# Spatial gating with tokens on partitions: wide products, a vector bias and turns in place of 32 small products

## The diff under test

The gating products now have the masked spatial weight as the stationary operand and the values of a head over all four chunks as 256 moving columns, so that tokens lie on partitions. The bias, loaded as one column per head, is added by the vector engine as it copies the result to SBUF; eight turns bring it back to features on partitions in the same banks, where the gate is multiplied as before. The value products of the attention are issued between the products and the turns. The pooling products run over the chunks first and the two 64-partition halves second.

```diff
-        b_sp = sb("b_sp", [1, SGH, P])
+        b_sp = sb("b_sp", [P, SGH])
...
+        gated = acc[:].rearrange("p a (j h d) -> p (a j) h d", j=2, h=SGH)
...
-                sp.dma_start(b_sp[:], dram("b_spatial", l)).then_inc(d_mid, 16)
...
+                    sp.dma_start(b_sp[:], dram("b_spatial", l).rearrange("o h t -> t (o h)")).then_inc(d_mid, 16)
...
                 for m in range(2):
                     dve.wait_ge(s_mixed, m + 1)
+                    dve.tensor_tensor(gated[:, :, 2 * m:2 * m + 2, :].rearrange("p j h d -> p h j d"),
+                                      bank[m][:].rearrange("p (h j d) -> p h j d", h=2, j=TJ),
+                                      b_sp[:, 2 * m:2 * m + 2].unsqueeze(2).unsqueeze(3).to_broadcast([P, 2, TJ, 64]), ALU.add).then_inc(s_biased, 1)
+                for m in range(2):
+                    dve.wait_ge(s_sgT, m + 1)
                     dve.wait_ge(s_u, 2)
                     dve.tensor_tensor(mixT[:, 2 + m, :], mixT[:, 2 + m, :], bank[m][:], ALU.mult).then_inc(s_sg, 1)
...
                 for m in range(2):
                     if m == 1:
                         pe.wait_ge(s_kpe, 1)
-                    for gg in range(2):
-                        g = 2 * m + gg
-                        for j in range(TJ):
+                    for j in range(TJ):
+                        for gg in range(2):
+                            g = 2 * m + gg
                             dst = bank[2 + m][64 * gg:64 * gg + 64, j * P:j * P + P]
...
-                pe.wait_ge(s_norm, 1)
-                for j in range(TJ):
-                    pe.wait_ge(s_vg, TJ)
-                    wait(pe, s_vatte, j - 1)
-                    pe.matmul(bank[4 + j % 2][:], latent[:, 2, j * P:j * P + P], w_ukv[:, :, NOPE:], start=True, stop=True).then_inc(s_vatt, 1)
-
                 pe.wait_ge(s_vn, 2 * TJ)
                 pe.wait_ge(s_wsTe, 1)
                 pe.wait_ge(s_u, 2)
                 for m in range(2):
                     for gg in range(2):
                         hd = 2 * m + gg
-                        for j in range(TJ):
-                            dst = bank[m][64 * gg:64 * gg + 64, j * P:j * P + P]
-                            pe.matmul(dst, v_sb[:, j, hd * 64:hd * 64 + 64], w_spT[:, hd, :], start=True, stop=False)
-                            i = pe.matmul(dst, ones[0:1, 0:64], b_sp[:, hd, :], start=False, stop=True)
+                        i = pe.matmul(bank[m][:, 256 * gg:256 * gg + 256], w_spT[:, hd, :], v_sb[:, :, hd * 64:hd * 64 + 64], start=True, stop=True)
                     i.then_inc(s_mixed, 1)
+
+                pe.wait_ge(s_norm, 1)
+                for j in range(TJ):
+                    pe.wait_ge(s_vg, TJ)
+                    wait(pe, s_vatte, j - 1)
+                    pe.matmul(bank[4 + j % 2][:], latent[:, 2, j * P:j * P + P], w_ukv[:, :, NOPE:], start=True, stop=True).then_inc(s_vatt, 1)
+                for m in range(2):
+                    pe.wait_ge(s_biased, m + 1)
+                    for j in range(TJ):
+                        i = pe.transpose(bank[m][:, j * P:j * P + P], gated[:, j, 2 * m:2 * m + 2, :].rearrange("p h d -> p (h d)"), ident)
+                    i.then_inc(s_sgT, 1)
```

More of the change, by code:

```diff
@@ L352, in mixer @@
         s_vn, s_wsT, s_wsTe, s_mixed, s_sg = sem("s_vn"), sem("s_wsT"), sem("s_wsTe"), sem("s_mixed"), sem("s_sg")
+        s_biased, s_sgT = sem("s_biased"), sem("s_sgT")
         s_dT, s_dTe, s_yT, s_yTe = sem("s_dT"), sem("s_dTe"), sem("s_yT"), sem("s_yTe")
```

## What the kernel has to compute

```python
def _pool_mixer(a, w_pool, pool_scale):
    ...
    d = (jnp.stack(means, axis=2) - af.reshape(b, s, POOL_GROUPS, POOL_CH)).astype(a.dtype)
    y = jnp.einsum('bsgc,gcd->bsgd', d, w_pool).reshape(b, s, POOL_WIDTH)
    return y * pool_scale

def _spatial_gating(u, v, w_spatial, b_spatial):      # SG_CHUNK = 128, SG_HEADS = 4, SG_DIM = 64
    b, s, _ = u.shape
    u = jax.nn.gelu(u)
    ...
    vn = vn.reshape(b, s // SG_CHUNK, SG_CHUNK, SG_HEADS, SG_DIM)
    causal = jnp.tril(jnp.ones((SG_CHUNK, SG_CHUNK), w_spatial.dtype))
    mixed = jnp.einsum('htk,bnkhd->bnthd', w_spatial * causal, vn) + b_spatial.T[:, :, None]
    return u * mixed.reshape(b, s, SG_WIDTH)
```

## The kernel as it stood

| | |
|---|---|
| Time, median of 3 runs | 2434.42 us (2418.03 to 2441.61) |
| Profiled execution, span | 2439.2 us |
| TensorE matmul busy | 2117.7 us (87%) |
| VectorE busy | 1845.4 us (76%) |
| ScalarE busy | 1355.7 us (56%) |
| Granted TensorE clock, mean | 0.915 |

### Its profile

The page is one execution under the profiler, slowest core; times in us unless marked ns, Lnnn a source line. Parts: engine busy times, 40 slices in busy tenths (PEclk is TensorE's granted clock), DMA queues, the critical chain, the costliest instruction groups (busy, mean ns, idle before and its releaser), DMA issues. The chain is left out here.

```text
span 2439.2 us, 37993 instructions
## 1 busy us (share of the span) xinstructions
PE 2117.7 (87%) x10096; PEld 1676.7 (69%) x10097; DVE 1845.4 (76%) x2420; ACT 1355.7 (56%) x1724; POOL 454.9 (19%) x345
## 2 busy tenths in 40 slices
PE   2899989999999999994079899889999999999960
PEld 0655577888888888883046457768888878888850
DVE  5636635899999998994773573579899889998957
ACT  2223411677777777772121342157777777777741
POOL 0200300122312222331020011012222222232210
PEclk9987889999999999997569778899999999999985
DMA  7025223799899999994732440279989989899847
GB/s 280 12 82 190 87 85 118 277 349 361 346 339 345 350 351 352 350 353 165 287 128 65 157 137 1 92 268 352 350 330 352 345 327 349 339 352 351 327 160 281
DMA packets 133901, 618.44 MB, mean 254 GB/s; under 512 B 21558, under 2 KB 24630, under 8 KB 80716
## 3 DMA queue, kind: packets, MB, share of 16 engines
q1 hardware_dynamic: 111180, 550.52, 59.9%
q0 software_dynamic: 22656, 67.13, 7.6%
HBM read 581.68 MB, written 43.65 MB: 256 GB/s over the span
## 5 line engine op out<-in xcount | busy, mean ns | idle before, releaser
L1110 POOL DMA_INDIRECT y_rows<-mixT,sidx x136 | 240.0, 1765 | 560.2 <-issue 428.5
L1352 DVE TENSOR_TENSOR w_lod<-raw_d,w_hid 128x2048 fp32r<-128x2048 f32 x136 | 312.6, 2298 | 35.0 <-ACT w_hid L1165 26.0
L1349 DVE TENSOR_TENSOR w_loa<-raw_gu,w_hia 128x2048 fp32r<-128x2048 f32 x136 | 310.2, 2281 | 9.4 <-ACT w_hia L1163 8.9
L1349 DVE TENSOR_TENSOR w_lob<-raw_gu,w_hib 128x2048 fp32r<-128x2048 f32 x136 | 310.2, 2281 | 0.0
L1163 ACT ACTIVATE w_hia<-raw_gu 128x2048 fp32r<-128x2048 f32 x136 | 261.3, 1921 | 26.7 <-PE bank L1507 21.9
L1178 ACT ACTIVATE mixT<-bank 128x512 f32<-128x512 f32 x272 | 147.9, 596 | 209.0 <-PE bank L1507 197.8
L1096 POOL DMA_INDIRECT mixT<-h_rows,gidx x138 | 134.0, 971 | 690.5 <-issue 684.5
L1357 DVE TENSOR_TENSOR hbT_lo<-bank,hbT_hi 128x512 fp32r<-128x512 f32 x272 | 175.2, 686 | 114.6 <-ACT hbT_hi L1171 114.6
L1165 ACT ACTIVATE w_hid<-raw_d 128x2048 fp32r<-128x2048 f32 x136 | 261.1, 1920 | 0.0
L1163 ACT ACTIVATE w_hib<-raw_gu 128x2048 fp32r<-128x2048 f32 x136 | 259.2, 1906 | 0.0
L1505 PE MATMUL bank<-w_hid,actT_hi 128*128 128x512 f32 x544 | 227.3, 418 | 12.7 <-DVE actT_lo L1393 12.7
(11 more groups left out here) (331 smaller groups left out, 3960.3 us busy)
## 6 DMA issues: line engine op xcount, KB each, us to landing
raw_gu<-in_w_gate SPq DMA_DIRECT2D x136, 1024.0 KB
raw_gu<-in_w_up SPq DMA_DIRECT2D x136, 1024.0 KB
raw_d<-in_w_down SPq DMA_DIRECT2D x136, 1024.0 KB
w_ada_sb<-in_w_ada SPq DMA_DIRECT2D x40, 1024.0 KB, 5.7
raw_gu<-y_rows SPq DMA_DIRECT2D x32, 1024.0 KB, 6.5
w_in_sb<-in_w_out SPq DMA_DIRECT2D x16, 512.0 KB, 7.2
w_in_sb<-in_w_in SPq DMA_DIRECT2D x2, 3072.0 KB, 21.8
hT<-in_w_ada SPq DMA_DIRECT2D x4, 1024.0 KB, 11.6
```

What stands on the lines that cost most here:

```text
L1110: by_rows(s, lambda rows: pool.indirect_dma_start(out=y_dram, in_=yb[s.par][0:rows], in_offset=None, out_offset=bass.IndirectOffsetOnAxis( ...
L1349: dve.tensor_tensor(w_lo[k][:].rearrange("p c g f -> p g c f"), raw_gu[s.par][:, :, 4 * k:4 * k + 4, :], w_hi[k][:].bitcast(F32).rearrange ...
L1352: dve.tensor_tensor(w_lo[2][:], raw_d[s.par][:], w_hi[2][:].bitcast(F32), ALU.subtract).then_inc(lo[2], 1)
```

## Timing with the edit

The kernel now needs 1.4% less time.

The changed kernel takes 2392.63 us (median of 5 runs, 2380.7 to 2409.79) against 2430.61 us for the kernel before (median of 5, 2418.03 to 2441.61). The ratio is 0.9857 with a 95% interval of 0.982 to 0.9893, so the gain is 35 us, and between 26 and 44 (the two medians differ by 38).

What follows compares the result with a forecast made beforehand. TensorE alone was taken to set the pace between the pooling products and the attention's first head. The projection starting 14.5 us earlier, twice, saves 29 us; 2434 less 29 gives 2405 us, range 2391 to 2421 eight times in ten.

Steps and rivals of the forecast that it cites:

- the lower clock: In layer one's gating of 15.8 us, TensorE's granted clock was read as 0.50 for half of the stretch.
- The removal and its sum: Between pooling products and first head: 32 small products per layer go, four wide ones come; projection starts 14.5 us earlier.
- The bias additions: Vector engine, behind the value products: two additions of about 0.7 us each, unseen.
- 32 small products exchanged for four wide ones: Gating, per layer: 32 small products, half of them bias rows, replaced by four of 256 columns taking 1.9 us.
- The alternating halves: Pooling products alternating column halves should bring nothing, because the mask product ends only as that loop does now.
- a drain at each switch of halves: Pooling products: a drain whenever the half switches would cost only some 3 us per layer, landing near 2411 us.
- Nothing behind it: After the first head's projection, starting near 153.3 us, nothing waits for another source; 14.5 us is saved twice.
- The way to end slower: Attention falls to the lower clock earlier and stays; 30 us or more per layer gives about 2440; over 1% slower 0.03.

## Looking back

### Why the prediction was right

**The main cause.** The bias was added on TensorE by one-row products, each between two products of 128 rows, and TensorE paused 0.17 us at each change of the row count, 32 times per layer, which is 5.4 us at the full clock. With the bias products widened to 128 rows by zeros, and every product kept, the gating fell from 15.78 us to 6.00. With the one-row products kept but issued in batches of four, so that the row count changes 8 times, it fell to 4.74. Of the 14.9 us that the change took out of each layer (some 30 of the 35 us) the widened bias products alone gave 11.4; with the bias products left out altogether the other 3.5 went too, so those are the 16 products themselves. The Trainium skill says in TensorEngine Tiling (Array Packing), under Key Properties, that changing the tiling mode, and not just the tile, drains the engine; these runs fit that, if one row against 128 is such a change of mode, which the trace does not name.

**More than a third of the cost came through the clock.** At the full clock the first 16 of the 32 products took 5.9 us (147.35 to 153.26), the last 16, at a granted 0.50, 9.9 us (153.26 to 163.13), and the pool weight's products behind them 3.7 us in place of 1.9. The forecast read the lower clock as half of the 15.8 us; it was 9.9 of them. The fall came in the stretch with the pauses, while the same 32 products without them were granted 1.00 throughout; as the stretch without the pauses is also shorter, the runs do not tell whether the pauses or the length brought the fall. So of the 14.9 us per layer about 5.8 us are the fall of the clock (4.0 in the gating, 1.8 behind it).

**The removal and its sum: right.** The forecast put 1.9 us for the wide products, 1.2 for the turns, 1.8 for the pool weight's products at the full clock, and the start of the first projection at 153.3 us; measured were 1.81, 0.87, 1.88 and 152.90. That makes 14.9 us per layer, against 14.5 forecast, and in both layers of the first traces the stretch from the turns of the spatial weights to the projection went from 30.0 to 15.1 us. The bias additions lay behind the value products, as forecast.

**What was credited to the wrong thing.** The forecast took the saving to be 32 small products exchanged for four wide ones, and did not ask why the small ones were slow. With the 16 narrow value products kept and only the bias rows left out, the projection came equally early, 15.1 us after the turns. The wide form with its turns was worth no more than that; it is a way to bring the bias off TensorE.

**The alternating halves: right.** The forecast gave them nothing, because the mask product ends later than the loop needs. In the changed kernel the wide products wait 1.17 us for the vector engine; with the old order of the pooling products the stretch was 15.1 us again. The forecast also priced a drain at each switch of halves at 3 us per layer. None showed: alternated, the 14 pooling products of one bank took 1.8 us (138.34 to 140.14), less than half of the 5.25 us that the 28 took before.

**"Nothing behind it" was too simple.** The forecast took the rest of the kernel to move up unchanged, 29 us in all. In two traces of each kernel the stages behind became shorter as well. The attention took 127.1 us in the mean of four stretches before and 123.0 in four after, at a granted clock of 0.77 to 0.79 before and 0.79 to 0.85 after. Its length follows the clock: 120.7 and 121.2 us at 0.84 and 0.85, 129.9 us at 0.77. The output projection and the start of the expert layer, behind it, took 134.0 us before and 129.9 after, the shorter form in three stretches of four, with the first 10 us at a granted 1.00 in place of 0.71. Each is some 4 us more per layer. Twice 14.9, 4 and 4 is 46 us, where the mean spans of these traces differ by 45; by all runs the gain is 35 us, between 26 and 44, so two traces of each kernel are too few to price what came behind the gating. The way to end slower that the forecast named, an attention at a lower clock, went the other way; its price was also added up wrongly, since 30 us per layer on top of 2405 gives 2465 us and not the 2440 stated. That in these traces every kernel with a short gating has the shorter attention is shown, if only by 0.8 us at the nearest; why the clock is granted otherwise there is not.

**Luck in the total.** The time of 2392.63 us lies 1.6 us inside the lower edge of the forecast, 2391 to 2421. The kernel before came at 2430.61 us in five runs, 4 us under the 2434.42 that the forecast started from, and the gating alone, 29.8 us, takes that to about 2401; what came on top was in no term of the sum and only just stayed inside the range.

### What to carry to other kernels

Before small products are made wide, compare their pace with that of like products elsewhere in the same trace: a doubled pace with a constant pause ahead of each weight load points at the neighbours, not at the shape. A bias that enters as a one-row product between 128-row products can be padded with zero rows, issued in batches, or left to the engine that evicts; here the three gave 18.6, 17.3 and 15.1 us, from the turns of the spatial weights to the first projection, where the mixed order took 30.0. The batches also wrote their results in another order, so 17.3 against 18.6 does not rank the first two. When a short stretch loses the clock, look behind it too: the next products, 1.9 us at the full clock, took 3.7 here.

### What the runs showed of the hardware

- A change between 128-row and one-row products (32 changes per layer) cost TensorE a pause of 0.17 us at the full clock and 0.33 us at half; a one-row product was otherwise as fast as one of 128 rows (0.59 us for four of either, with the pause). A pause of 0.16 to 0.17 us also stood between products with 128 and with 64 stationary columns, both ways, in the kernel before; no run varied that.
- TensorE's busy time did not show this: in the gating of the kernel before, the windows view has 15.78 us busy of 15.78 us, at a granted clock of 0.68.
- Narrow products that write the two 64-partition halves in turn run closer together: 1.8 us for the 14 pooling products of one bank (138.34 to 140.14) in the changed kernel, against 5.25 us for the 28 of both banks before.
